# A limit of four gathers in flight in a two-block transformer kernel

## The diff under test

Ahead of each gather from the fifth on, GpSimd waits until the set four places earlier in the order has landed. The wait for the buffer stays.

```diff
@@ -226,6 +226,7 @@
         SETS = len(ORDER)
+        FLIGHT = 4
         set_at = {name: n for n, name in enumerate(ORDER)}
@@ -770,6 +771,8 @@
                 if n == QT * SLOTS:
                     pool.wait_ge(a_full.sem, len(a_jobs))
                     pool.wait_ge(hn_in_psum.sem, 2)
+                if n >= FLIGHT:
+                    landed_set(pool, n - FLIGHT)
                 gp.indirect_dma_start(out=rows_of(n), out_offset=None, in_=t["peer_" + kind][0],
                                       in_offset=bass.IndirectOffsetOnAxis(ap=expert[tt][:, slot:slot + 1], axis=0)).then_inc(rows_ld[buffer_of[n]], 16)
```

## The computation

```python
def _peer(h, w_query, sub_keys, u, v):
    ...
    def chunk(xc):
        ...
        experts = e1 * PEER_N_KEYS + e2
        g = jax.nn.softmax(best, axis=-1)
        u_sel = jnp.take(u, experts, axis=0)
        act = jax.nn.gelu(jnp.einsum('cd,chkd->chk', xc, u_sel).astype(jnp.float32), approximate=False)
        v_sel = jnp.take(v, experts, axis=0)
        return jnp.einsum('chk,chkd->cd', (g * act).astype(v.dtype), v_sel)
```

## The kernel as it stood

| what | before |
|---|---|
| time, median of 3 runs | 1570.65 us (1570.04 to 1581.18) |
| the profiled execution | 1569.82 us |
| its span | 1567.9 us |
| PE / DVE / ACT / POOL busy | 79% / 66% / 27% / 36% |
| moved by DMA | 435.45 MB, 278 GB/s over the span |
| of that, q0 (software, GpSimd's queue) | 306.26 MB |
| gathers (line 773): first and last issue | 217.1 us, 960.7 us |
| one gather on GpSimd | 0.93 to 0.95 us as a rule |
| chain of waits: PE / POOL / issue | 43% / 26% / 11% |

### Profiler output for the unedited kernel

The page is one execution under the profiler, slowest core; times in us unless marked ns, Lnnn a source line. Parts: engine busy times, 40 slices in busy tenths (PEclk is TensorE's granted clock), DMA queues, the critical chain, the costliest instruction groups (busy, mean ns, idle before and its releaser), DMA issues.

```text
span 1567.9 us, 17592 instructions
## 1 busy us (share of the span) xinstructions
PE 1241.9 (79%) x6525; PEld 896.3 (57%) x6525; DVE 1042.0 (66%) x1923; ACT 426.4 (27%) x738; POOL 570.7 (36%) x626
## 2 busy tenths in 40 slices
PE   6988896577777645646565557999999999899997
PEld 4545574244443212222222224989889999899996
DVE  5767465877586866487655653677777777656556
ACT  1145312111110211111111012343334655344332
POOL 4100024766766766767676675001010000000000
PEclk9997898788897778767877788999999999999999
DMA  9843147999999999999999999678849556446561
GB/s 329 335 134 138 49 177 267 358 367 355 363 358 372 381 355 376 407 376 371 358 410 337 405 366 327 237 251 275 287 150 320 163 185 210 142 151 199 187 210 71
DMA packets 179708, 435.45 MB, mean 278 GB/s; under 512 B 13881, under 2 KB 84610, under 8 KB 179638
## 3 DMA queue, kind: packets, MB, share of 16 engines
q0 software_dynamic: 84384, 306.26, 51.4%
q1 hardware_dynamic: 94214, 126.18, 24.1%
q10 hardware_dynamic: 1040, 2.10, 0.4%
HBM read 433.44 MB, written 2.14 MB: 278 GB/s over the span
## 4 chain that ended last, share of the span: by engine, by line
PE 43%; POOL 26%; issue 11%; DVE 8%; DMA 5%; another core or an unknown queue 3%; ACT 2%; SPq 0%; DVEq 0%; POOLq 0%
POOL arena L773 19%; PE quad L1457 13%; POOL ring L773 7%; PE quad_a L1562 7%; PE quad_a L1471 5%; PE quad_a L1167 3%; DMA ring<-in_ffn_w_gu_dram 2%; PE quad_a L1263 2%; PE quad L1245 2%; PE quad_a L1639 2%; DMA arena<-in_peer_v_dram,arena 1%; PE quad_a L1627 1%; PE quad_a L1411 1%; PE quad_a L1485 1%
## 5 line engine op out<-in xcount | busy, mean ns | idle before, releaser
L1411 PE MATMUL quad_a<-arena 128*128 128x512 f32 x384 | 199.3, 681 | 144.0 <-DMA arena<-in_peer_v_dram,arena 76.6
L1411 PEld LDWEIGHTS quad_a<-arena 128*128 128x128 f32 x384 | 83.2, 222 | 259.5 <-issue 244.2
L773 POOL DMA_INDIRECT arena<-in_peer_v_dram,arena x193 | 186.0, 964 | 101.0 <-issue 58.0
L773 POOL DMA_INDIRECT arena<-in_peer_u_dram,arena x168 | 175.2, 1043 | 72.5 <-issue 48.8
L1457 PE MATMUL quad<-u_hi,w_hi 128*128 128x256 f32 x704 | 199.1, 283 | 2.0 <-DVE u_lo L1954 2.0
L1457 PE MATMUL quad<-u_lo,w_hi 128*128 128x256 f32 x704 | 198.9, 283 | 0.0
L1457 PE MATMUL quad<-u_hi,w_lo 128*128 128x256 f32 x704 | 198.7, 282 | 0.0
L1912 DVE TENSOR_TENSOR w_lo<-ring,w_hi 128x2048 fp32r<-128x2048 f32 x66 | 150.7, 2290 | 54.0 <-ACT w_hi L957 53.5
L716 POOL DMA_DIRECT2D arena<-in_w_ada_dram x60 | 31.7, 531 | 399.0 <-DVE arena L1705 396.8
L1411 PE MATMUL quad<-arena 128*128 128x512 f32 x204 | 114.4, 710 | 72.6 <-DMA arena<-in_peer_v_dram,arena 56.6
L951 ACT ACTIVATE arena<-ident,arena 128x128 f32<-128x128 f32 x192 | 60.8, 390 | 367.4 <-issue 204.9
(11 more groups left out here) (365 smaller groups left out, 2426.7 us busy)
## 6 DMA issues: line engine op xcount, KB each, us to landing
ring<-in_ffn_w_gu_dram SPq DMA_DIRECT2D x44, 1024.0 KB, 9.5
arena<-in_w_ada_dram POOLq DMA_DIRECT2D x60, 512.0 KB, 6.4
ring<-in_ffn_w_down_dram SPq DMA_DIRECT2D x22, 1024.0 KB, 5.1
ring<-in_w_mix_in_dram SPq DMA_DIRECT2D x20, 1024.0 KB, 5.2
arena<-in_peer_w_query_dram SPq DMA_DIRECT2D x4, 2048.0 KB, 8.0
ring<-in_w_ada_dram POOLq DMA_DIRECT2D x12, 512.0 KB, 10.7
arena<-in_w_in_dram SPq DMA_DIRECT2D x3, 2048.0 KB, 35.4
arena<-in_w_out_dram SPq DMA_DIRECT2D x2, 2048.0 KB, 10.6
```

The source lines that it names most:

```text
L773: gp.indirect_dma_start(out=rows_of(n), out_offset=None, in_=t["peer_" + kind][0], in_offset=bass.IndirectOffsetOnAxis(ap=expert[tt][:, sl ...
L1411: last = te.matmul(sum_side[tt][:, cols], diag[:, i % DIAGS], rows_of(n)[:, cols], start=(slot == pe_slots[0]), stop=(slot == pe_slots[-1] ...
```

## Expected

The prediction took the DMA engines to bound the gather stage at about 1.42 us a set; 1.45 to 1.5 us adds 0.03 to 0.08 us times 512, 15 to 40 us, 28 us taken, giving 1598 us, range 1560 to 1670 us.

## On the chip

The kernel now needs 6.6% more time.

The kernel with four gathers in flight takes 1676.39 us (median of 10 runs, 1671.67 to 1680.21), beside 1572.39 us for the kernel before on the same chip (10 runs). The ratio is 1.0657, with a 95% interval of 1.0636 to 1.0677: 104 us slower.

The account below looks back on a forecast made before the run.

Parts of the forecast that it names:

- the change removes no transfer: In the gather stage, the 512 sets of 0.52 MB all remain; the change only adds a wait leaving four in flight.
- a set can't come sooner than a quarter of the latency plus GpSimd's wake-up: In the gather stage with four sets in flight, this floor was put at 1.45 to 1.5 us a set.
- later stages pass the delay on whole: After the gathers, later stages begin when the last set is added, so 15 to 40 us comes with nothing in return.
- the time would rise by over 1%: For the whole kernel, the outcome slower by over 1%, given a chance of 0.57.
- the wake-up: GpSimd's delay after a landing, named as an addition to the quarter of the latency, with no size given.
- two readings, 4.8 and 6.8 us: Issue-to-use times of two sets at the end of the gathers; their quarters are 1.20 and 1.70 us.
- the step before at 1.42 us: In the gather stage, the time a set that DMA takes now, from two stretches at 365 and 371 GB/s.
- A quarter of 6.8 us: Step of 1.70 us from the set issued at 960.74, with some four ahead of it, at the end of the gathers.
- The 4.8 us: Issue-to-use time of the set issued at 952.79 behind a 3.28 us pause; its quarter, 1.20 us, is below DMA's 1.42 us.
- The other side: In the gather stage, latency near 4.8 us keeps DMA full, ending at about 1565 us; no separate chance, within 1% had 0.33.

## Afterwards

### Why the prediction had the direction right and the size wrong

**The main cause.** The limit of four gathers in flight turned the latency of a gather into the pace of the stage. From a landing, over GpSimd's start of the next gather, to the landing of that one took 6.53 us in a loop read from the trace, and 6.7 us on the mean (four steps of 1.669 us); four sets share it, and 1.669 us is more than the 1.455 us a set that the stage took without a limit. The difference, 0.214 us times 511, is 109 us, and the profiled spans differ by 108.8 us. The depth is at fault, and the same code with another number shows it:

| in flight | time, us | kernel before on the same chip, us | step, us a set | loop (step x depth), us |
|---|---|---|---|---|
| 1 | 3436.37 | 1580.57 | 5.10 | 5.1 |
| 3 | 1857.92 | 1573.40 | 2.01 | 6.0 |
| 4 (the change) | 1676.39 | 1572.39 | 1.67 | 6.7 |
| 6 | 1588.71 | 1580.57 | 1.49 | seldom the limit |
| 12 | 1591.73 | 1580.57 | 1.51 | not the limit |
| wait never holds (20 places back) | 1572.22 | 1573.40 | 1.45 | not the limit |

The step is the time from the first gather's start to the last one's, divided by 511. The loop grows slowly from one set to four, so the step falls almost as the depth rises. With six in flight GpSimd paused for more than 0.33 us ahead of 53 gathers only, where it was 317 with four and 31 without a limit, and DMA brought 363 GB/s from 300 to 900 us, beside 317 and 372: the limit sets the pace no more.

**What was right.** The forecast said that the change removes no transfer, that with four in flight a set can't come sooner than a quarter of the latency plus GpSimd's wake-up, that later stages pass the delay on whole, and, as the likeliest outcome, that the time would rise by over 1%. All four held. The part behind the last gather lasted 607.2 us before and 607.7 us after.

**The step that failed** is the wake-up: the forecast named it and then put it at nothing. Its sum took the step as a quarter of the latency alone, 1.45 to 1.5 us a set around the middle of two readings, 4.8 and 6.8 us, and so came to 15 to 40 us, 28 us of it in the forecast. The step was 1.67 us, above even the 1.6 us of the range's upper end, and the loss 104 us. The latency wasn't what was wrong. The middle of the two readings is 5.8 us, and with four in flight the time from issue to landing was 5.79 us in the median. What was missing is the 0.74 us from a landing to the start of the gather that it releases. A quarter of it is 0.19 us, over 511 steps 95 us. The forecast's own latency with this term gives (5.8 + 0.74) / 4 = 1.63 us, where the loop read from the trace gives 1.63 and the whole stage 1.67. In the kernel before, GpSimd waits for no landing, so there the delay lies on no path; in the loop every set pays its quarter of it. The same sum holds at the other depths: (5.2 + 0.74) / 3 = 1.98 us with three in flight, where 2.01 was measured, and 4.3 + 0.74 = 5.04 us with one, where it was 5.10.

**A smaller slip goes the other way.** The forecast put the step before at 1.42 us, from the GB/s of two stretches. The first and the last gather of that trace give 1.455 us. By this the quarter of 5.8 us, 1.45 us, would have cost nothing, so the loss that was forecast, small as it was, came in part from a base set too low, by 0.035 us a set or 18 us in all.

**One agreement is luck.** A quarter of 6.8 us is 1.70 us, within 2% of the step that came. But that set had four others ahead of it, so five were in flight and not four, and it took 1.0 us longer than the 5.79 us at four; and its quarter leaves the wake-up out. Two errors nearly cancel. The 4.8 us belonged to a set that followed a pause, and lies nearer to the 4.3 us of a set alone.

**What one gather is made of.** With one in flight, the 5.1 us are 0.74 us to GpSimd's start and 4.3 us to the landing, of which 0.94 us are on GpSimd. Rows of half the length took 3.3 us to the landing in place of 4.3, so by an estimate in a straight line about 2.0 us of the 4.3 go by the bytes. The Trainium skill, in its page "DMA: Bandwidth & Descriptors", section "Anatomy of one DMA — SWDGE (gpsimd) path", gives a DMA from GpSimd a fixed part of about 2.0 us and adds the bytes at 436 GB/s, by which this set is an estimated 3.2 us. That page of the Trainium skill counts the making of the descriptors in, so the time to compare is the 4.3 us from issue to landing, 1.1 us more; without GpSimd's 0.94 us it is 3.4 us. The halved rows saved 1.0 us, where the rate in the Trainium skill gives an estimated 0.6. By that sum of the Trainium skill, with the 0.74 us from the traces, the loop would be an estimated 3.9 us, a quarter of it 1.0 us, and four in flight would cost nothing. The loop was 5.1 us with one in flight and 6.7 us with four, and the measurement decides.

**The other side, that a shorter queue keeps DMA full** and ends near 1565 us, did not come about at any depth tried: six in flight took 1588.71 us and twelve 1591.73 us, 0.6% and 0.9% over the 1580.57 us of the kernel before on the same chip (intervals 0.2% to 0.9% and 0.5% to 1.2%, which overlap). The instruction itself is not what costs this, since the wait that never holds gave a ratio of 0.9995 (0.9972 to 1.0017). With twelve places only 19 waits ended with a landing, none longer than the usual pause, so the limit didn't hold GpSimd there either. Why it cost anything stays open.

### What to carry to other kernels

A limit on transfers in flight sets a step of (wake-up + time from issue to landing at that depth) / depth. Read the time from transfers that had one fewer than that number ahead of them, and add what the waiting engine takes from a landing to its next issue: here this term, 0.74 us, was most of the loss. If the result comes near the step that DMA keeps by itself, the limit is too low; here four lost 6.6% and six 0.6%. Where buffers already bound how far the issuer ran ahead, a second, tighter bound gave nothing at any depth that was tried.

### What the runs showed of the hardware that was not expected

GpSimd began its next gather 0.74 us after VectorE began on the same landing, and the value repeated: the median is 0.74 us over 251 landings with one in flight, over 150 with three and over 77 with four.

The busy share of the DMA engines hides lost throughput. In the stretch from 400 to 500 us it was 0.97 at 365 GB/s without the limit and 0.90 at 310 GB/s with four in flight: 376 GB/s for a full share, and 344. With three in flight, from 300 to 500 us, 0.81 went with 262 GB/s, or 323. The queue of the gathers shows why, on the profile pages of the kernel before and of the one with four in flight (packets, MB, share of 16 engines' span):

```profile
q0 software_dynamic: 84384, 306.26, 51.4%
...
q0 software_dynamic: 84384, 306.26, 51.7%
```

The packets are the same, but the shares are of 1567.9 and 1676.7 us: 806 us and 867 us of the engines' time. With one in flight it is 29.4% of 3434.5 us, 1010 us. The same packets are counted as busy for longer when fewer sets are in flight, so the bytes moved are the surer reading.

Half the bytes of a lone gather saved 1.0 us, as if they moved at about 262 GB/s (0.262 MB in 1.0 us), well under the 365 GB/s of the filled queue. Only two lengths were run.
